# The first token tile's scores within the query product, and the early down units split 44 and 4 around the gate rounds

## The edit

The scores of token tile 0 are made one matmul at a time behind the query tiles, into banks 5 and 7, and land in the space of the spilled residual X; VectorE's first top16 is cut in two halves. 44 down units instead of 40 run before the slots are needed, none within the gate rounds, and 4 behind them; the loads of down units 48 to 51 are issued behind the loads of the first gates. The three points at which GpSimd waits for a look-up move from units 11, 23, 36 to 8, 20, 32. The angle reduction works on 528 columns instead of 1056, and the cosine is the sine of pi/2 less the angle's absolute value, with one more ScalarE step.

```diff
-EB, EG = 40, 8
+EB, EG = 44, 4
...
+        SC0 = X
+        score = lambda i: SC + i * 2048 if i else SC0
...
             for c in range(NGC):
                 sp.wait_ge(S["g_evac"], S.base("g_evac") + GB + 8 * (c + 1))
                 sp.dma_start(io["gates"][c], reg(STG[c % 2], GCHUNK * P)).then_inc(S[f"g_stored{c % 2}"], 16)
-                for n in range(EG):
-                    if 8 * c < 12 * (n + 1) <= 8 * (c + 1):
-                        load_down(EB + NSLOT + n)
...
             load_gates(0)
             load_gates(1)
+            for n in range(EB + NSLOT, EA + NSLOT):
+                load_down(n)
...
-            LOOK = {11: 1, 23: 2, 36: 3}
+            LOOK = {8: 1, 20: 2, 32: 3}
...
             def set_cs(u):
                 wait("s5_ang", u + 1)
-                for h in range(2):
-                    act_(reg(CSD + u % 2 * 1056 + h * 528, 528), reg(ANG + h * 528, 528), ACT.Sin, "~s5_cs")
+                act_(reg(CSD + u % 2 * 1056 + 528, 528), reg(ANG + 528, 528), ACT.Sin, "~s5_cs")
+                act_(reg(ANG, 528), reg(ANG + 528, 528), ACT.Abs)
+                act_(reg(CSD + u % 2 * 1056, 528), reg(ANG, 528), ACT.Sin, "~s5_cs", scale=-1.0, bias=float(np.pi / 2))
...
+            def score_0(g):
+                wait("spilled", 16)
+                wait("s0_mm", g + 1)
+                act_(reg(SC0 + g * 512, 512), bank(5 + 2 * (g % 2)), ACT.Copy, "~s0_set")
             for v in range(16):
                 wait("unit_done", units["query"] + v + 1)
                 act_(reg(QT + v * T, T), bank(far_bank(v)), ACT.Copy, "~bank_free")
+                if v and v % 4 == 0:
+                    score_0(v // 4 - 1)
...
+            score_0(3)
             hi_d(0)
             hi_d(1)
-            wait("spilled", 16)
...
-            for tb in range(4):
-                wait("sc_mm", tb + 1)
+            for tb in range(1, 4):
+                wait("sc_mm", tb)
...
-                for n in range(EG):
-                    if 8 * c < 12 * (n + 1) <= 8 * (c + 1):
-                        gelu_early(EB + n)
-                        if n < EG - 2:
-                            hi_d(EB + n + 2)
-            hi_d(EA)
+            for n in range(EB, EA):
+                gelu_early(n)
+                if n < EA - 1:
+                    hi_d(n + 2)
...
+            def score_0(hh):
+
+                if hh == 0:
+                    pe.wait_ge(S["keys_in"], S.base("keys_in") + 16)
+                if hh % 4 == 0 and hh >= 8:
+                    pe.wait_ge(S["s0_set"], S.base("s0_set") + hh // 4 - 1)
+                pe.wait_ge(S["bank_free"], S.base("bank_free") + 4 + tiles["query"] + hh + 1)
+                last = mm(bank(5 + 2 * (hh // 4 % 2))[:, (hh % 4) * P:(hh % 4 + 1) * P], reg(QT + hh * T, P),
+                          reg(KEYS + hh * P, P), start=True, stop=True)
+                if hh % 4 == 3:
+                    last.then_inc(S["s0_mm"], 1)
+
             for v in range(16):
                 far_tile(pe, "query", v, H, 0, KT, (lambda k: w_("h2_ready", k + 1)) if v == 0 else None)
                 tables_after("query", v)
+                if v:
+                    score_0(v - 1)
+            score_0(15)
...
             pe.wait_ge(S["hsplit"], S.base("hsplit") + 1)
+            pe.wait_ge(S["s0_set"], S.base("s0_set") + 4)
...
-            with pe.Fori(0, EG // NSLOT) as i:
-                for x in range(12 * NSLOT):
-                    r, u_ = x // 12, x % GB
-                    pe.wait_ge(S["b_hot"], S.base("b_hot") + i * (12 * NSLOT) + (x + 1))
-                    pe.wait_ge(S["g_evac"], S.base("g_evac") + i * (12 * NSLOT) + (x + 1))
+            with pe.Fori(0, TD // 4 // GB) as i:
+                for u_ in range(GB):
+                    pe.wait_ge(S["b_hot"], S.base("b_hot") + i * GB + (u_ + 1))
+                    pe.wait_ge(S["g_evac"], S.base("g_evac") + i * GB + (u_ + 1))
                     for t in range(4):
                         last = mm(bank(u_)[:, t * P:(t + 1) * P], reg(OA + u_ * 512 + t * P, P),
                                   reg(OB + u_ * 512 + t * P, P), start=True, stop=True)
                     last.then_inc(S["g_mm"], 1)
-                    if x % 12 == 0:
-                        pe.wait_ge(S["d_loA"], S.base("d_loA") + i * NSLOT + (EB + r + 1))
-                        pe.wait_ge(S["e_g"], S.base("e_g") + i * NSLOT + (EB + r + 1))
-                    down_part(draw(r), DHI + (r % 2) * 1024, 6 + r % 2, x % 12 * 2, x % 12 * 2 + 2)
+            for r in range(EG):
+                pe.wait_ge(S["d_loA"], S.base("d_loA") + EB + r + 1)
+                pe.wait_ge(S["e_g"], S.base("e_g") + EB + r + 1)
+                down_unit(draw(r), DHI + (r % 2) * 1024, 6 + r % 2)
...
-                ts(reg(ANG, 528), reg(ANG + 528, 528), np.pi / 2, None, ALU.add)
-                reduced(reg(ANG, 1056), reg(T5, 1056), 1056, "s5_ang")
+                reduced(reg(ANG + 528, 528), reg(T5, 528), 528, "s5_ang")
...
-                wait("sc_set", i * 4 + 4)
-                top16([reg(SC + i * 2048 + hh * P, P) for hh in range(16)], PV, PUI, "sc_free")
+                if i:
+                    wait("sc_set", i * 4)
+                    top16([reg(score(i) + hh * P, P) for hh in range(16)], PV, PUI, "sc_free")
+                else:
+                    wait("s0_set", 2)
+                    top16([reg(score(0) + hh * P, P) for hh in range(8)], PV, PUI, None)
+                    wait("s0_set", 4)
+                    top16([reg(score(0) + hh * P, P) for hh in range(8, 16)], PV + 128, PUI + 128, "sc_free")
```

More of the change, by code:

```diff
@@ L111 @@
                    ("rt7", 1), ("e2_set", 1), ("rt9", 1)],
-    "act_1": [("sc_set", 16)],
+    "act_1": [("sc_set", 12)],
     "act_2": [("gate_e", 1)],
@@ L119 @@
                   ("ss6", 4), ("ss7", 1), ("ss8", 1), ("ss9", 1)],
-    "pe_1": [("row_mm", 16), ("sc_mm", 4), ("gla_tr", 9)],
+    "pe_1": [("row_mm", 16), ("sc_mm", 3), ("gla_tr", 9)],
     "pe_2": [("diag_mm", 16), ("slots_mm", 1), ("gla_sc", 8)],
@@ L1066, in _ @@
                 act_(reg(HS + b * 512, 512), bank(4 + b), ACT.Copy, "~hs_set")
-            for tb in range(4):
-                wait("sc_mm", tb + 1)
+            for tb in range(1, 4):
+                wait("sc_mm", tb)
                 for b in range(4):
-                    act_(reg(SC + tb * 2048 + b * 512, 512), bank(4 * (tb % 2) + b), ACT.Copy, "~sc_set")
+                    act_(reg(score(tb) + b * 512, 512), bank(4 * ((tb - 1) % 2) + b), ACT.Copy, "~sc_set")
             def gelu_early(n):
@@ L1559, in _ @@
                 tables_after("query", v)
+                if v:
+                    score_0(v - 1)
+            score_0(15)
             drained("query")
             pe.wait_ge(S["s5_K"], S.base("s5_K") + 16)
-            pe.wait_ge(S["keys_in"], S.base("keys_in") + 16)
             pe.wait_ge(S["hsplit"], S.base("hsplit") + 1)
+            pe.wait_ge(S["s0_set"], S.base("s0_set") + 4)
             for k in range(KT):
@@ L1569, in _ @@
             last.then_inc(S["hs_mm"], 1)
-            for tb in range(4):
-                if tb >= 1:
+            for tb in range(1, 4):
+                if tb == 2:
                     pe.wait_ge(S["hs_set"], S.base("hs_set") + 2)
-                if tb >= 2:
-                    pe.wait_ge(S["sc_set"], S.base("sc_set") + 4 * (tb - 1))
+                if tb == 3:
+                    pe.wait_ge(S["sc_set"], S.base("sc_set") + 4)
                 for hh in range(16):
-                    last = mm(bank(4 * (tb % 2) + hh // 4)[:, (hh % 4) * P:(hh % 4 + 1) * P],
+                    last = mm(bank(4 * ((tb - 1) % 2) + hh // 4)[:, (hh % 4) * P:(hh % 4 + 1) * P],
                               reg(QT + hh * T + tb * P, P), reg(KEYS + hh * P, P), start=True, stop=True)
                 last.then_inc(S["sc_mm"], 1)
-            pe.wait_ge(S["sc_set"], S.base("sc_set") + 16)
+            pe.wait_ge(S["sc_set"], S.base("sc_set") + 12)
             def down_part(raw, hi, b, j0, j1):
@@ L2297, in _ @@
                 sg = reg(SELX + i * 384, 128), reg(SELX + i * 384 + 128, 128), reg(SELX + i * 384 + 256, 128)
-                wait("sc_set", i * 4 + 4)
-                top16([reg(SC + i * 2048 + hh * P, P) for hh in range(16)], PV, PUI, "sc_free")
+                if i:
[6 more added lines that the diff above has]
+                    top16([reg(score(0) + hh * P, P) for hh in range(8, 16)], PV + 128, PUI + 128, "sc_free")
                 if i == 0:
+                    wait("hs_mm", 1)
                     do(v.tensor_copy(io16[:, :].rearrange("p (r h) -> p r h", r=TOPK),
```

## The computation

```python
def peer(h, w_query, sub_keys1, sub_keys2, expert_down, expert_up):
    hf = h.reshape(T, D)
    q = (hf @ w_query).reshape(T, PEER_HEADS, 2, D_KEY // 2)
    s1 = jnp.einsum("thk,hnk->thn", q[:, :, 0], sub_keys1)
    s2 = jnp.einsum("thk,hnk->thn", q[:, :, 1], sub_keys2)
    v1, i1 = lax.top_k(s1, PEER_TOPK)
    v2, i2 = lax.top_k(s2, PEER_TOPK)
    cand = (v1[..., :, None] + v2[..., None, :]).reshape(T, PEER_HEADS, 256)
    cand_idx = (i1[..., :, None] * N_KEYS + i2[..., None, :]).reshape(T, PEER_HEADS, 256)
    top_s, pos = lax.top_k(cand, PEER_TOPK)
    idx = jnp.take_along_axis(cand_idx, pos, axis=-1)
    gates = jax.nn.softmax(top_s, axis=-1)
    # per token: gelu(h . expert_down[idx]), weighed by the gates, times expert_up[idx]
```

## Where the time went without the edit

| what | value |
|---|---|
| median of three runs | 2900.68 us (2898.79 to 2905.92) |
| the profiled execution's own time | 2897.77 us |
| its span | 2895.8 us |
| mean granted TensorE clock | 0.975 |
| PE busy, DVE busy, ACT busy, POOL busy | 2710.0, 1834.5, 947.4, 851.8 us |
| query product's last matmul ends | about 539 us |
| 40 early down units on TensorE | 557 to 729 us |
| top16 and look-ups on VectorE | 546 to 753 us |
| gate rounds | 757 to 933 us |
| store of the last gates, load of the first | 7.24 us from 934.35, 5.27 us from 941.66 |

### One profiled run, no edit

One profiled execution on the slowest core, in us unless ns is written; L12 is line 12 of the kernel. 1 busy time (PEld: TensorE's weight loads), 2 busy tenths in 40 slices (PEclk: granted clock), 3 DMA queues, 4 the chain that ended last, 5 costly groups with the idle time before them and its releaser, 6 DMA issues.

```text
span 2895.8 us, 36157 instructions
## 1 busy us (share of the span) xinstructions
PE 2710.0 (94%) x12891; PEld 2132.0 (74%) x12891; DVE 1834.5 (63%) x3290; ACT 947.4 (33%) x1223; POOL 851.8 (29%) x546
## 2 busy tenths in 40 slices
PE   4999899999588999999999999999998999899997
PEld 2455344799476899999999887698666777588875
DVE  5743766799999788778878898540118633360432
ACT  2324222333466232323233222533233233332221
POOL 2100011255110434444444321243122134244442
PEclk8999999999799999999999999999999999899998
DMA  8511344333244999898998897325323532122221
GB/s 330 178 53 60 114 144 142 133 123 123 80 160 175 318 317 313 313 318 311 311 317 311 287 311 261 104 87 123 76 71 122 163 109 87 59 95 95 95 95 58
DMA packets 191366, 502.62 MB, mean 174 GB/s; under 512 B 30800, under 2 KB 79984, under 8 KB 189216
## 3 DMA queue, kind: packets, MB, share of 16 engines
q1 hardware_dynamic: 141680, 317.30, 33.0%
q0 software_dynamic: 49584, 184.04, 18.0%
HBM read 454.42 MB, written 46.86 MB: 173 GB/s over the span
## 4 chain that ended last, share of the span: by engine, by line
PE 61%; issue 17%; DVE 13%; POOL 5%; DMA 2%; ACT 1%; DVEq 1%; POOLq 0%; ACTq 0%; SPq 0%
PE psum L1601 18%; PE psum L1888 14%; PE psum L1588 12%; PE psum L539 6%; PE psum L524 6%; POOL l_r L844 4%; DVE arena L1936 3%; DVE arena L1933 2%; DVE look_oh L1933 2%; DVE arena L2283 1%; DVE arena L2280 1%; DVE arena L2281 1%; DVE arena L1940 1%; PE psum L1342 1%; PE psum L1624 1%
## 5 line engine op out<-in xcount | busy, mean ns | idle before, releaser
L869 ACT ACTIVATE arena<-psum 128x512 f32 (+7 forms) x486 | 326.9, 685 | 1186.8 <-PE psum L1588 361.5
L1933 DVE TENSOR_TENSOR arena<-arena 128x384 f32<-128x384 f32 (+6 forms) x390 | 306.6, 791 | 487.9 <-ACT arena L869 269.5
L844 POOL TENSOR_TENSOR l_r<-arena,l_r 128x1024 fp32r<-128x1024 f32 x144 | 351.5, 2441 | 702.6 <-ACT l_r L483 702.6
L1601 PE MATMUL psum<-e_r,e_r 128*128 128x512 f32 x2304 | 542.3, 392 | 7.1 <-DVE e_r L1933 7.1
L1588 PE MATMUL psum<-e_r,e_r 128*128 128x384 f32 x2048 | 539.3, 342 | 7.4 <-issue 3.9
L1601 PEld LDWEIGHTS psum<-e_r,e_r 128*128 128x128 f32 x2304 | 433.4, 189 | 95.8 <-issue 5.0
L869 ACT ACTIVATE e_r<-arena 128x1024 fp32r<-128x1024 f32 x256 | 270.2, 1057 | 360.3 <-PE psum L1601 343.9
L1588 PEld LDWEIGHTS psum<-e_r,e_r 128*128 128x128 f32 x2048 | 372.3, 190 | 19.0 <-issue 6.7
L1588 PE MATMUL psum<-e_r,l_r 128*128 128x384 f32 x1024 | 347.9, 340 | 0.0
L828 POOL DMA_INDIRECT arena<-in_down_rows,arena x128 | 163.8, 1280 | 290.2 <-DVE arena L1940 123.6
L828 POOL DMA_INDIRECT arena<-in_up,arena x128 | 164.5, 1285 | 277.4 <-DVE arena L2399 144.2
(11 more groups left out here) (224 smaller groups left out, 3438.3 us busy)
## 6 DMA issues: line engine op xcount, KB each, us to landing
arena<-in_down SPq DMA_DIRECT2D x128, 512.0 KB, 4.4
arena<-in_up SPq DMA_DIRECT2D x128, 512.0 KB, 6.7
arena<-in_w_ada POOLq DMA_DIRECT2D x48, 512.0 KB, 6.8
scratch_gates<-arena SPq DMA_DIRECT2D x12, 2048.0 KB, 7.2
arena<-scratch_gates SPq DMA_DIRECT2D x32, 768.0 KB, 9.5
arena<-in_w_in SPq DMA_DIRECT2D x44, 512.0 KB, 3.3
arena<-in_w_query SPq DMA_DIRECT2D x16, 512.0 KB, 3.2
arena<-in_w_glu SPq DMA_DIRECT2D x16, 512.0 KB, 3.2
```

The lines of the kernel that those rows point to most:

```text
L844: nc.gpsimd.tensor_tensor(rr(lo, 1024, "l"), reg(RING + q % NSLOT * SLOT, 1024), rr(hi, 1024, "l").bitcast(F32), ALU.subtract).then_inc(S[ ...
L869: do(sc.activation(out, in_, f, **kw), sem)
L1601: last = mm(bank(2 * tt_ + hf), rr(w__ + tt_ * P, P), rr(x__ + hf * 512, 512), start=(first and n == 0), stop=(final and n == 2))
L1933: do(v.tensor_tensor(out, a, b, op), sem)
```

## On the chip

Change in run time: -0.24%.

| | before | after |
|---|---|---|
| median | 2898.69 us (20 runs) | 2891.35 us (20 runs, 2886.83 to 2900.65) |
| ratio | | 0.9976, 95% interval 0.9967 to 0.9984 |
| the profiled execution's own time and span | 2897.77, 2895.8 us | 2889.62, 2887.9 us |

The change makes the kernel 7 us faster (0.24%, by the interval 4.6 to 9.6 us). The time before is now the median of 20 runs; the three of the earlier table are among them.

A forecast was written before the change was run, and what follows sets the result against it. VectorE was taken to set the pace from query product to first up product, with TensorE becoming later before the rounds; 4 + 16 - 8.5 gave some 12 us of gain, so 2889 us, range 2879 to 2903.

The forecast's parts named there:

- VectorE's selection: Before the gate rounds: earlier first-tile scores end top 16 and look-ups at 741, TensorE's 44 units at 750; 4 us gained.
- Step that held: the rounds: In the 96 gate rounds: no low part left, 6 x 2.1 = 12.6 us less; rounds end near 912, not 933.
- warmer start: At the start of the gate rounds: raises their saving from 12.6 us to about 14.
- the tail: Rounds' end to first up product: 4 units, 17 us, and unit 48's load wait; about 24 us against 15.5, losing 8 to 9.
- The feared way to the other side: Gate rounds: TensorE clock at half throughout, matmuls outlast VectorE's 1.63 us, costing 42 us: 2931 us; chance of slower overall 0.10.
- Off the path, as forecast: Around the query product: narrower angle steps and score matmuls moved into it are off the path or cancel.

## Looking back

### Why the prediction was right in direction and too large in size

**Outcome.** Forecast: 12 us faster, 2889 us, range 2879 to 2903. Measured: 2891.35 us, in the range, and 7 us (0.24%) faster. That the time lies 2 us from the forecast is in part luck: the kernel before has a median of 2898.69 us over 20 runs, 2 us below the 2900.68 that the forecast started from, so of the forecast gain 4 to 5 us are missing and not 2. The stretch between the query product and the first up product became 4.9 us shorter: slots ready 0.3 us sooner, gate rounds 16.4 shorter, tail 11.8 longer. The forecast's sum was 4 + 16 - 8.5.

**Main cause of the outcome.** GpSimd's low-part subtractions (for each down unit it takes the rounded weights off the raw ones) hold VectorE up, and VectorE sets the end of the index selection and of the rounds. Taking them out of the rounds is where the gain comes from: the rounds fell from 179.4 to 163.0 us, and in the kernel before, with those subtractions cut from 1024 to 16 columns and nothing else moved (part of the result is left out), they fell to 164.8. The same subtractions then lay on top of VectorE's last look-up, which went from 11.9 to 23.6 us and ate 11.7 of its 14.9 us lead; with short subtractions and the softmax exponential placed earlier (part of the result left out again) it took 12.0 us, and with the exponential alone placed earlier 21.6. This agrees with the Trainium skill, "SBUF — State Buffer", section "Who interferes with whom": an operation of VectorE with two SBUF inputs contends with one of GpSimd that reads SBUF, and whichever is issued second waits for the other's whole instruction. The rows agree in kind and size: 1.22 us became 3.30 under a subtraction of 2.59 that had started 0.38 us before it. The top-16 operations, with one input, kept their times, as that section says of operations with at most one SBUF input outside the two-port modes: in the kernel before, a find-index step took 0.28 us at 724.06, under a subtraction (722.32 to 724.72), and 0.28 at 725.36, between two.

**Step that failed: that VectorE's selection (top 16 and look-ups) ends some 12 us sooner, so that TensorE becomes the later one, for 4 us of gain and a shorter start of the rounds.** The earlier scores did give VectorE 12 us at the second tile. The prediction then carried that lead to the end, although its own row of a round stretched from 1.63 to 3.73 us showed what a subtraction under VectorE costs, and although in the kernel before the three look-ups beside running units took 21.6 to 23.6 us and only the last, behind them, 11.9. It priced this in the rounds and forgot it in the look-up. With the exponential wait, told next, it left 0.3 of 4 us.

**The second miss in that step** is ScalarE's order. The softmax exponential stood behind the gelu of unit 43 and came 2.95 us late; with it placed behind unit 41 the slots were ready 3.6 us sooner. The kernel then took 12.2 us less than before instead of 7, but the two intervals overlap. What was lost is only in part the price of the four extra units. With the earlier scores kept and the split left at 40 and 8, the exponential was in time and the look-up still took 17.4 us; the slots came 9.1 us sooner and the kernel took 11.0 us less than before. The split alone, without the earlier scores, gave a look-up of 17.7 us and changed the time by -5.8 to +1.7 us. So each half puts 5.5 to 5.8 us onto the look-up, and both together 11.7.

**Step that held: the rounds.** The forecast worked out 12.6 us, about 14 with a warmer start, and then entered 16 in its sum without saying where the other 2 come from; nor does its end of the rounds at 912 fit, as 933 less 4 and 14 is 915. Measured: 16.4, with the end at 915.2, so the 16 was near by luck. The short subtractions account for 14.6, 2.4 each instead of the 2.1 read off VectorE. The rest, 1.8, goes with the down matmuls that no longer stand between the gate matmuls; its cause was not tested further. The "warmer start" did not come: TensorE stood 5.37 us ahead of the transposes, and these took 2.18 us as before. Nor would it have paid: with no stop, in the kernel with the exponential moved, they took 1.15, and the stretch from their start to the last gate matmul was 163.0 us all the same.

**Step that was mis-sized: the tail, 8 to 9 us lost.** Measured 11.8. Four units of 4.2 us and unit 48 behind them are 21, against 15.5 before, so 5.6 come with this order of the work. The other 6.2 are the load of unit 48, issued behind the wait for the last gate stores and the two gate loads: a stop of 3.46 us, and then 7.00 instead of 4.18 us for the unit at the lower clock, the part that the prediction left out. With that load issued ahead of all these the tail was 21.1 us. In the slow unit the granted clock was 0.50, in the four before it 1.00. This agrees with the Trainium skill, "TensorE: Matmul & The Clock Gate", section "What's actually happening", which has TensorE at 1.2 GHz after idling and at 2.4 GHz when kept busy.

**The feared way to the other side** was a clock at half speed through the rounds. It did not happen: the granted clock was 0.50 only until 763 and 1.00 from 765 to 915, with TensorE busy 112.5 of 158 us in pieces of 1.15 us and gaps of 0.47.

**Off the path, as forecast:** VectorE was done with the tables and the split of the hidden state at 525.4 us and with the first half of the top16 at 535.4, and then waited 7.34 us for scores. The 2.4 us that the last angle step saved (5.26 us before, 2.86 after, from first to last operation) only made that wait longer. The narrow angle steps were not run alone.

### What to carry to other kernels

When work is moved on an engine that seems to have time, look at what else runs beneath it: here GpSimd's 2.4 us subtraction costs VectorE 2.1 to 2.4 us, so it was free only under operations that it didn't slow (the top-16 steps) or where VectorE waits anyway. Carry a lead from one end of a chain to the other only after each link has been priced under its new neighbours, the in-order queue of a helper engine (an exponential behind a gelu) and of the DMA issuer (a load behind two others) included. Two halves of a change can share a resource; run each alone: here one half measured 11.0 us (8 to 14) and both together 7.0 (4.6 to 9.6), which the intervals do not tell apart.

### What the runs showed of the hardware

- TensorE's granted clock was 1.00 from 765 to 915 us, in rounds with 1.15 us of matmuls and 0.47 us of idle time each; behind a single stop of 3.46 us it was 0.50 from 935.5 to 941.0, and unit 48 took 7.00 us instead of 4.18.
- VectorE's operations under one GpSimd subtraction of 1024 columns: a group of four 128x128 fp32 tensor_scalar 1.11 to 3.21 us, a bf16 tensor_tensor of 2048 columns 1.23 to 3.30 us. With subtractions of 16 columns (0.22 us each) the tensor_tensor took 1.23.
- A table load of ScalarE cost 1.28 us, with the next activation 0.01 us behind it.
